# The last four weight units of each stage by token halves, and the gated-delta stages of VectorE one step earlier, in a two-layer trunk on one core

## The diff under test

It has three parts.

**1. Token halves at the end of a stage.** The last four weight units before each of the four norms go through a new function `tail`. PE takes all four units for tokens 0 to 127 first, and then all four for tokens 128 to 255. At the first boundary the four units belong to four panels, which now lie in four PSUM tiles (instead of two used in turn); at the third to two panels; at the second and the fourth to the last panel alone. DVE's `tail` adds each panel's first half (512 elements a partition), takes its statistics, aggregates, norms tile 0 and splits the next stage's first two weight units; only then it does the same for the second half. At the last norm each half is normed at once (four tiles), and the output transfers go in that order. The two lead splits, which ACT and DVE did before the norm, now stand inside it. `layer_norm(k)` becomes `norm_scale(k, t)` on ACT.

**2. `new_x` by pairs.** The tiles go by 0 and 1, 2 and 3, 4 and 5, 6 and 7, one pair for a step, on PE, ACT and DVE. PE still waits for `xlo` of the tiles up to 2y + 1 in step y.

**3. The empty step of `mix1` on DVE** moves from step 4 to behind the block's transposition: L1892 and L1898 are now in step 4, L1912 in step 5, L1919 to L1926 in step 6, and step 7 is empty.

Besides, the loop over the four MLP quarters on PE runs one round less, and the last round is written out.

```diff
             for r in range(8):
-                c, t = divmod(r, TT)
+                t, c = divmod(r, 4)
...
+            def tail(n, act, units):
+                ah, al = act
+                for t in range(TT):
+                    c = slice(t * P, (t + 1) * P)
+                    for u, buf, ks, first, opens, ends in units:
+                        if t == 0:
+                            if first is not None:
+                                pe.wait_ge(S("evacuated"), first)
+                            pe.wait_ge(S("lo_ready"), n * UNITS + (u + 1 + UNITS))
+                        o = ring[buf][:, t * WIDE:(t + 1) * WIDE]
...
+                        if t:
+                            last.then_inc(S("unit_used"), 1)
+                        elif ends:
+                            last.then_inc(S("tail"), 1)
...
-                for y, tiles in enumerate((range(0, 4), range(4, 6), range(6, 8), ())):
-                    for r in tiles:
-                        turn(r)
+                for y in range(4):
+                    turn(2 * y)
+                    turn(2 * y + 1)
                     pe.wait_ge(S("xlo"), 8 * k + 2 * y + 2)
                     yield
...
-            drive(blocks(P_OUT0, B_OUT0 + 4, "A", H, (0, 1, 0, 1), WIDE, per=1, u0=28, k0=14), 4, 28)
+            tail(P_OUT0, H, [(28 + j, j, (14, 15), B_OUT0 + (5, 6, 6, 6)[j], True, True) for j in range(4)])
...
-            drive(blocks(P_OUT1B, B_OUT1B + 4, "A", H, (0, 1, 0, 1), WIDE, per=2, u0=24, k0=12), 8, 24)
+            drive(blocks(P_OUT1B, B_OUT1B + 4, "A", H, (0, 1, 0, 1), WIDE, per=2, u0=24, k0=12), 4, 24)
+            tail(P_OUT1B, H, [(28, 0, (12, 13), B_OUT1B + 7, True, False), (29, 0, (14, 15), None, False, True),
+                              (30, 1, (12, 13), B_OUT1B + 8, True, False), (31, 1, (14, 15), None, False, True)])
...
             def new_x(k):
-                norm(0)
+                low(0)
                 norm(1)
-                for r in range(4):
-                    norm(r + 2)
-                    low(r)
+                norm(2)
+                low(1)
                 yield
-                for r in range(4, 6):
-                    norm(r + 2)
+                for r in (2, 4, 6):
+                    norm(r + 1)
                     low(r)
+                    low(r + 1)
+                    if r < 6:
+                        norm(r + 2)
...
+            def tail(k, n, b, panels, ahead=None):
+                dve.wait_ge(S("evacuated"), b + 2)
+                for t in range(TT):
+                    for x, (j, buf, u) in enumerate(panels):
+                        o, add = xres[:, t, j * WIDE:(j + 1) * WIDE], ring[buf][:, t * WIDE:(t + 1) * WIDE]
+                        if t == 0:
+                            dve.wait_ge(S("tail"), TAILS[k] + x + 1)
+                            st(tt(o, o, add, ALU.add))
+                            st.settle()
+                        else:
+                            used(n, u)
+                            tt(o, o, add, ALU.add).then_inc(S("evacuated"), 1)
+                            dve.wait_ge(S("evacuated"), b + x + 3)
+                        st(nc.vector.bn_stats(stats[:, t, j, :], o))
+                    st.settle()
+                    nc.vector.bn_aggr(...).then_inc(S("ln_var"), 1)
+                    dve.wait_ge(S("ln_in"), 32 * (k + 1))
+                    dve.wait_ge(S("ln_var"), TT * k + t + 1)
+                    if t == 0 and k < 3 and stop != 1:
+                        ln_tile(k, 0)
+                        for u in range(LEAD):
+                            split(ahead, u, WIDE)
+                    elif k == 3 or stop == 1:
+                        for c in range(4):
+                            ln_tile(k, TT * c + t)
...
                 bounded(E1[:, 4:8, :], qkv[:, 4:8, :])
                 yield
-                yield
                 dve.wait_ge(S("kq"), g1)
...
                                     Q0.rearrange("p a t -> p (a t)")).then_inc(S("X1_ready"), 1)
                 yield
+                yield
                 for lv in range(1, 7):
```

More of the change, by code:

```diff
@@ L69 @@
 HOPS_MLP = 4 * (2,) + 56 * (1,)
+TAILS = (0, 4, 5, 7)
 HC = 64
@@ L703, in body @@
                              first=b + (4 + j + 1) if q == 0 else None, end=q == UNITS - 1, ready=ready)
+                    if late:
+                        tail(n, H, [(8 * UNITS - late + q, 3, (KT - 2 * late + 2 * q, KT - 2 * late + 2 * q + 1), None, False,
+                                     q == late - 1) for q in range(late)])
                 body(0, then(new_x(k), 24))
-                with pe.Fori(1, FG) as f:
+                with pe.Fori(1, FG - 1) as f:
                     body(f)
+                body(FG - 1, late=4)
             mlp(P_MLP0, B_MLP0, 1)
@@ L922, in new_x @@
             def new_x(k):
-                for tiles in (range(0, 4), range(4, 6), range(6, 8), ()):
+                for tiles in ((0, 1), (2, 3), (4, 5), (6, 7)):
                     for r in tiles:
                         c, t = divmod(r, TT)
+                        if r == 1:
+                            norm_scale(k - 1, 1)
                         if r < 7:
@@ L1159, in mlp @@
                     body(f, True)
-                body(FG - 1, k == 0)
+                body(FG - 1, False)
             mlp(P_MLP0, B_MLP0, 0)
-            layer_norm(1)
+            norm_scale(1, 0)
+            for u in range(LEAD):
+                wide(P_L1)(u)
             st.leave_straight()
@@ L1390, in _ @@
             st.leave_straight()
-            interleave(None, (), 8, wide(P_OUT1B), (), nothing, True, begun=True, u0=24)
-            layer_norm(2)
+            interleave(None, (), 8, wide(P_OUT1B), (), nothing, False, begun=True, u0=24)
+            norm_scale(2, 0)
+            for u in range(LEAD):
+                wide(P_MLP1)(u)
             mlp(P_MLP1, B_MLP1, 1)
-            layer_norm(3)
+            norm_scale(3, 0)
+            norm_scale(3, 1)
         @block.vector
@@ L1740, in hook @@
                         add_residual(b + j, j, bufs[j], scale, stat)
-                return [per * j + per - 1 for j in range(4)], hook
+                return [per * j + per - 1 for j in range(panels)], hook
             interleave(lora_acts(), HOPS_LORA, 2 * UNITS, narrow(P_GROUPS0), (), nothing, True, True)
@@ L1755, in _ @@
             st.leave_straight()
-            interleave(None, (), 4, wide(P_OUT0), *out_hook(P_OUT0, B_OUT0 + 4, (0, 1, 0, 1), 1, 28, False, True), stop != 1,
+            interleave(None, (), 4, wide(P_OUT0), *out_hook(P_OUT0, B_OUT0 + 4, (0, 1, 0, 1), 1, 28, False, True, 0), False,
                        begun=True, u0=28)
-            layer_norm(0)
+            tail(0, P_OUT0, B_OUT0 + 4, [(j, j, 28 + j) for j in range(4)], P_MLP0)
             if stop == 1:
-                for r in range(8):
-                    ln_tile(0, r)
                 return
@@ L1782, in hook @@
                             add_residual(f_ * 8 + (b0 + j), j - 4, j - 4, mixer is not None, last)
-                    interleave(mixer, HOPS_MLP, 8 * UNITS, wide(n), [UNITS * j + UNITS - 1 for j in range(8)], hook, ahead,
-                               begun=True, wait=2)
+                    interleave(mixer, HOPS_MLP, 8 * UNITS, wide(n), [UNITS * j + UNITS - 1 for j in range(8 - last)], hook,
+                               ahead, begun=True, wait=2)
                 body(0, True, False, then(new_x(2 * k + 1), 56))
```

69 lines of the change are left out of this document (32 added, 37 removed).

## The computation

```python
D_MODEL, SEQ, DEPTH = 2048, 256, 2
D_FF = 4 * D_MODEL
DN_ALPHA = (2 * DEPTH) ** 0.25
...
def layer_norm(x, g, b):
    mu = jnp.mean(xf, axis=-1, keepdims=True)
    var = jnp.mean(jnp.square(xf - mu), axis=-1, keepdims=True)
    return ((xf - mu) * lax.rsqrt(var + LN_EPS) * g + b).astype(x.dtype)
...
def sq_relu_mlp(x, w1, w2):
    return jnp.square(jax.nn.relu(x @ w1)) @ w2
...
for layer in range(DEPTH):
    h = (attention and RWKV-7) or gated_deltanet(...)  @ w_out
    x = layer_norm(DN_ALPHA * x + h, ln1_g[layer], ln1_b[layer])
    x = layer_norm(DN_ALPHA * x + sq_relu_mlp(x, mlp_w1[layer], mlp_w2[layer]), ln2_g[layer], ln2_b[layer])
```

## Where the time went without the edit

| | us |
|---|---|
| median of 3 runs (2976.15 to 2980.04) | 2978.5 |
| the profiled execution | 2979.19 |
| its span | 2977.5 |
| PE busy in it | 2908.2 (98%) |
| DVE busy | 1843.6 (62%) |
| ACT busy | 1447.9 (49%) |

### Profiler output for the unedited kernel

How to read it: one execution, slowest core, us unless ns; L and a number is a source line. 1 busy time by engine, 2 the same in 40 slices (tenths; PEclk the granted TensorE clock), 3 DMA queues, 4 the chain that set the end, 5 groups by cost and what they waited for, 6 DMA issues and landing times.

```text
span 2977.5 us, 53693 instructions
## 1 busy us (share of the span) xinstructions
PE 2908.2 (98%) x20900; PEld 2529.5 (85%) x20900; DVE 1843.6 (62%) x2535; ACT 1447.9 (49%) x2249; POOL 15.0 (1%) x31
## 2 busy tenths in 40 slices
PE   8999999899999999999999999999999999999997
PEld 8888897788888888889889987999877888888886
DVE  5777776755555555565667666566667555455565
ACT  5544544343443434435666664466654444344442
POOL 0000000000000000000000000000000000000000
PEclk9999999999999999999999999999999999999999
DMA  7433444565555556544344444534445555555553
GB/s 266 120 115 115 119 133 147 188 204 195 186 191 191 187 191 192 194 154 135 128 135 136 142 142 142 190 130 143 139 173 181 193 191 185 195 187 191 191 188 110
DMA packets 156765, 493.82 MB, mean 166 GB/s; under 512 B 15600, under 2 KB 50416, under 8 KB 155296
## 3 DMA queue, kind: packets, MB, share of 16 engines
q1 hardware_dynamic: 153488, 475.33, 49.2%
q0 software_dynamic: 2800, 14.94, 1.3%
q10 hardware_dynamic: 288, 0.79, 0.1%
HBM read 488.89 MB, written 2.10 MB: 165 GB/s over the span
## 4 chain that ended last, share of the span: by engine, by line
PE 89%; DVE 6%; ACT 3%; issue 1%; DMA 0%; DVEq 0%; ACTq 0%; SPq 0%
PE pp L430 43%; PE mp L430 12%; PE pp L414 8%; PE mp L414 8%; PE pp L416 4%; PE mp L416 4%; DVE wl L1412 1%; PE mp L836 1%; PE mp L790 1%; PE mp L805 1%; ACT wh L904 1%; PE mp L842 1%; PE mp L782 1%; DVE xres L1499 0%; PE mp L573 0%
## 5 line engine op out<-in xcount | busy, mean ns | idle before, releaser
L1412 DVE TENSOR_TENSOR wl<-raw,wh 128x1024 fp32r<-128x1024 f32 (+1 forms) x936 | 1101.7, 1184 | 825.2 <-ACT wh L904 824.3
L904 ACT CAST wh<-raw 128x1024 fp32r<-128x1024 f32 (+1 forms) x936 | 944.7, 1018 | 887.5 <-PE pp L430 295.6
L430 PE MATMUL pp<-aT,wh 128*128 128x256 f32 x3680 | 707.6, 292 | 11.6 <-DVE wl L1412 11.6
L430 PEld LDWEIGHTS pp<-aT,wh 128*128 128x128 f32 x3680 | 575.1, 192 | 30.1 <-issue 19.7
L430 PE MATMUL pp<-aT,wl 128*128 128x256 f32 x1840 | 521.5, 283 | 0.0
L414 PE MATMUL pp<-aT,wh 128*128 128x512 f32 x1024 | 364.1, 400 | 0.5 <-issue 0.4
L430 PE MATMUL pp<-wh,hTh 128*128 128x512 f32 x896 | 358.0, 400 | 2.9 <-DVE wl L1412 1.5
L414 PE MATMUL mp<-aT,wh 128*128 128x512 f32 x1024 | 359.1, 396 | 0.0
L430 PEld LDWEIGHTS pp<-aT,wl 128*128 128x128 f32 x1840 | 353.3, 192 | 0.0
L430 PE MATMUL pp<-wh,hTl 128*128 128x512 f32 x896 | 349.5, 390 | 0.0
L430 PE MATMUL pp<-wl,hTh 128*128 128x512 f32 x896 | 349.2, 390 | 0.0
(11 more groups left out here) (307 smaller groups left out, 3051.0 us busy)
## 6 DMA issues: line engine op xcount, KB each, us to landing
raw<-in_w_dram SPq DMA_DIRECT2D x800, 512.0 KB, 3.4
raw<-in_w_dram SPq DMA_DIRECT2D x136, 384.0 KB, 3.5
ws<-in_ln_dram POOLq DMA_DIRECT2D x8, 1024.0 KB, 7.7
xres<-in_x_dram POOLq DMA_DIRECT2D x1, 2048.0 KB, 11.6
out_dram<-xres SPq DMA_DIRECT2D x8, 256.0 KB, 2.0
ws<-in_lora_dram POOLq DMA_DIRECT2D x8, 192.0 KB, 4.4
xres<-in_xt_dram POOLq DMA_DIRECT2D x2, 512.0 KB, 7.9
ws<-in_c_dram POOLq DMA_DIRECT2D x1, 576.0 KB, 7.2
```

What stands on the lines that cost most here:

```text
L430: last = mm(o, lhs, rhs, start=opens and m == 0, stop=end and kk == 1 and m == 2, skip_group_check=True)
L904: nc.scalar.copy(wh[:, q % RING, :, 0:width], raw[:, q, :, 0:width]).then_inc(S("hi_ready"), 1)
L1412: tt(wl[:, q % RING, :, 0:width], raw[:, q, :, 0:width], f(wh[:, q % RING, :, 0:width]), ALU.subtract).then_inc(S("lo_ready"), 1)
```

## Forecast, written ahead of the run

The chain of waits was taken as 89% PE, so only time in which PE stands still or runs at the lower clock could change. Terms -4.9 + 18.6 + 1.7 - 5.1 - 7.5 = +2.8 gave 2981 us against the median, range 2972 to 2991.

## Timing with the edit

About level: a run takes 0.2% more time than it did.

| | before | after |
|---|---|---|
| median, 20 runs each | 2979.74 us (2975.12 to 2984.45) | 2984.78 us (2980.92 to 2987.64) |
| ratio, 95% interval | | 1.002 [1.0014, 1.0026] |
| profiled execution | 2979.19 | 2986.79 |
| its span | 2977.5 | 2985.1 |
| PE busy | 2908.2 | 2911.0 |

The changed kernel is slower by 5.0 us, 0.2%. It was forecast at 2981 with a range of 2972 to 2991. The time lies inside the range, 3.8 above the forecast. The forecast called it no change that can be told, with 0.2% or 6 us as the bound. The measured difference stands at that bound, and 20 runs of each are enough to show it: the interval, 4.2 to 7.8 us, does not hold zero. So the changed kernel is slower, by little. The two profiled executions lie 7.6 us apart, and not all of that is the change.

What follows compares the result with a forecast made beforehand.

Steps and rivals of the forecast that it cites:

- first boundary's opening: At the first boundary, DVE does more before the first weight unit, which starts at 574.2 instead of 573.67: +0.5 us.
- second: At the second boundary, halves and fewer tiles turned open the stage at 1291.2 instead of 1295.05: -3.8 us.
- third, with PE's wait there: At the third boundary, opening at 2246.8 instead of 2248.43, with PE waiting 1.0 for units 30 and 31's tile: -1.6 us.
- nine pair waits and one more pair turned inside: Steps 1 to 3 of three boundaries: PE waits 1.8 each, 16.2, plus 2.4 for pairs turned between units: +18.6 us.
- clock: First units of the three inner stages: 4.8 us each at 1.2 GHz, half lost, 7.2 instead of 5.5: +1.7 us.
- end: Behind the last matmul, DVE's last norm step starts at 2969.2 instead of 2974.34: -5.1 us.
- part 3: In the eight gated delta groups, PE's wait for the block's transposition goes whole: -7.5 us, bounds 0 and -9.
- wait for the norm's parameters: At the first boundary, DVE asks 7 us earlier and waits 1.0 for the parameters' transfer, bounds 0 and 2.4.
- the rival of the new DVE steps turning into a wait: DVE stands in step 4 with weight splits behind it; the 7.5 are not gained: 2989, chance 0.14.
- The rival of a fall in the pair waits: Pauses of 1.8 in every 8 us lower the clock once more at each boundary, 5.1 each: 2996, chance 0.08.
- The rival of the clock that stays up: At all three inner boundaries one turn keeps 2.4 GHz; 7.2 not lost and turns faster: 2972, chance 0.10.
- The halves don't help where they stand: First half's chain waits for both halves at the end and second boundary; -5.1 and -3.8 go: 2990, chance 0.05.

Runs made afterwards that it cites:

- splits_first: Changed kernel, at the first boundary ACT casts and DVE splits the two lead units before the wait for the norm's parameters; 2982.39 us, ratio 1.0013 to the kernel before.
- pairs_ahead: Changed kernel with eight steps in `new_x` instead of four, each pair turned one weight unit ahead; 2974.25 us, ratio 0.9987 to the kernel before.
- after_again: Changed kernel run once more, unchanged, for its profile alone; profiled at 2986.24 us.
- pairs_alone: Kernel before with part 2 alone (tiles turned by pairs); 2993.71 us against 2978.55, ratio 1.0052.
- round_written: Kernel before with only the last MLP round written out on TensorE; 2979.19 us against 2978.55, ratio 1.0002.
- halves_alone: Changed kernel with `new_x` as before and part 3 undone, leaving token halves at all four norms; 2976.18 us against 2979.86, ratio 0.9986.
- before_again: Kernel before run once more, unchanged, for its profile alone; profiled at 2982.71 us.
- step_and_end: Kernel before with part 3 and the token halves at the last norm, nothing else of the change; 2966.17 us, ratio 0.9953.
- step_end_second: Part 3 and last-norm halves, plus halves at the second boundary with pairs turned one unit ahead there; 2964.78 us, ratio 0.995 to the kernel before.
- step_alone: Kernel before with part 3 alone (the empty step on VectorE moved); 2969.26 us against 2978.55, ratio 0.997.
- end_alone: Kernel before with the token halves at the last norm alone; 2977.40 us against 2979.86, ratio 0.9991.

## Looking back

### Why the prediction came out right

The sum was +2.8; the steps of it, by what the runs showed:

| step | predicted | measured |
|---|---|---|
| first boundary's opening | +0.5 | +1.6 |
| second | -3.8 | -3.7 |
| third, with PE's wait there | -1.6 | -1.3 |
| nine pair waits and one more pair turned inside | +18.6 | 9 x 1.81 + 2.4 = +18.7 |
| clock | +1.7 | (14.0 - 11.3) / 2 = +1.4 |
| end | -5.1 | -4.8 |
| part 3 | -7.5 | -8.6 in the trace, -9.3 alone |
| sum | +2.8 | +3.3 |

The mechanism is the one that was forecast: gains of the openings, of the end and of part 3, given back in nine pair waits. That the two sums lie only 0.5 apart is in part luck, since the first boundary came out 1.1 dearer and part 3 gained 1.1 more. The measured difference of 5.0 is 1.7 above the sum of the terms, and its cause is not shown (see what stays open).

**The first boundary** is the step with the largest error. The wait for the norm's parameters was taken at 1.0 with 2.4 as its upper bound, and measured 2.17. The landing did not come forward as hoped: DVE could start at 561.46, against 550.7 + 10.8 = 561.5. (The transfer was issued 0.4 later in this profile and took 10.3; that is all the credit there was.) The price of a wait that I could work out from two rows should have been taken as they gave it, 561.5 - 559.1 = 2.4, without a credit that no row showed. splits_first confirms the cause.

**The pair waits** are the main step, and it held: nine at the places named, at a cost of 1.81 each against 1.8. The idle time itself is 1.56, since 0.25 more goes into the last transposes running out. "DVE is idle and ready each time, so the wait doesn't grow" held as well, 1.56 in all nine. Part 2 alone gives the term by itself, and pairs_ahead takes it away.

**The half panel** was taken at 1.35 and measured 1.33; its addition 0.68 against 0.70.

**PE's wait before unit 30** was taken at 1.0 and measured 0.87 of idle time.

**Part 3.** The masks were to start at 1494.5, the gating at 1496.5 and the splits behind them at 1498.2. The changed kernel runs 12.6 later at this place:

```profile
1507.17 1.29 DVE L1948 TENSOR_TENSOR ws<-mp,ws 128x512 f32<-128x512 f32 x2
1509.15 1.23 DVE L1954 TENSOR_TENSOR ws<-ws 128x1024 f32<-128x1024 f32 x1 [0.69 <-ACT ws L1252]
...
1510.65 2.36 DVE L1452 TENSOR_TENSOR wl<-raw,wh 128x1024 fp32r<-128x1024 f32 x2
```

Less 12.6 that is 1494.6, 1496.6 and 1498.1. So the splits were in time, and the rival of the new DVE steps turning into a wait falls: no weight split appears as PE's releaser there. What I left out was the wait for L1898 (0.6), which went too.

**The clock.** The rival of a fall in the pair waits falls with the windows: the mean granted clock is 1.00 over the three stretches of some 30 us that hold all nine. The other three profiles with the same waits (after_again, pairs_alone, splits_first) show no fall there either. The Trainium skill, TensorE: Matmul & The Clock Gate, section "A second HAM failure mode: psum-queue depth-cycling", names brief, frequent pauses as a cause of a swinging clock; by this case's trace pauses of 1.56 us once in two units are no such cause.

The prediction took from its rows that a fall needs an idle PE of 2.8 us. The trace of before has a shorter one that it overlooked. In layer 1 PE waits 2.14 us for a weight split, outside all that the change touches, and just behind it the clock is at 1.2 GHz for 3.4 us:

```profile
1380.20:1382.30 2.10, 0.01 (x1) 0.00 (x0) 2.06 (x5) 1.68 (x2) 0.00 (x0) 1.00 0.00 0
1383.10:1386.30 3.20, 3.20 (x16) 3.20 (x16) 3.20 (x6) 3.14 (x4) 0.00 (x0) 0.50 0.54 164
```

All thirteen profiles have this wait (2.14 to 2.16 us). Ten have the fall beside it; pairs_alone, pairs_ahead and round_written do not, and round_written is 1.0 us quicker over this place than before. So a pause only 0.6 us longer than a pair wait had a fall beside it in ten of thirteen, and the rival deserved more than the 0.08 that it got.

The rival of the clock that stays up falls too: 5.8, 3.0 and 5.2 us stand at 1.2 GHz. I took 4.8 for all three, 14.4 against the 14.0 measured. For before I counted 11.0, from windows that end up to 0.2 us early; it was 11.3. So the term came out at +1.4 and not at +1.7.

**The halves don't help where they stand**: they do, at the second boundary (2.5) and at the end (4.8). At the third their gain of 1.3 goes into PE's wait before unit 30. At the first they cost 2.6, as much as they gain at the second, since four panels' halves, two splits and the parameters' wait stand one behind the other on DVE. Over the three inner boundaries the halves by themselves lose or gain nothing that can be told; the end carries them.

**What stays open.** The sum of the measured terms is +3.3. The first profiles of the two kernels differ by 7.6. Of that, 0.4 stands before the first boundary, and the rounds 4, 8 and 5, which only before ran at the quick pace, give 1.2, 0.9 and 1.7. That leaves 3.4. The second profiles differ by 3.5 (2986.24 less 2982.71), of which one quick round is 1.7, so 1.8 is left. The three parts alone give 15.2 - 9.3 - 3.7 = 2.2. The medians differ by 5.0, with 4.2 to 7.8 as the interval. The 2 us between could be quick rounds that the changed kernel has less often. The five profiles of kernels with pairs at all three boundaries had 1, 1, 2, 2 and 2 quick rounds, the eight others 4, 2, 3, 2, 3, 2, 2 and 0. That is too few to tell, so it isn't shown.

### What to carry to other kernels

A step that makes data for its own successor in the same step has no cover. Before an order "by need" replaces one that looks like it works ahead for nothing, look for the transfer from producer to user and count what of it lay beside other work; here 9 x 1.81 us did. Where a unit of work is halved to let a norm start sooner, the gain is whole where the engine that norms has nothing else to do (the end: 4.8 us), and gone where other work or a transfer stands between the halves. And of edits that come as one, each should be timed alone: part 3 and the halves at the end are 13.7 us faster together, and the pairs alone take back 15.2.

### What the runs showed that I had not expected

**Two paces of the same matmuls.** The units of the MLP's first product (16 matmuls) take either 2.77 or 2.83 us, and keep one of the two through a round of 32 units. A round differs by 1.7 us, of which the seams to its neighbours sometimes give a few tenths back. The clock is not the cause. A window in the fourth round of the two profiles of before, the quick one and then the other:

```profile
1150.00:1170.00 20.00, 20.00 (x117) 17.48 (x116) 12.02 (x11) 9.29 (x10) 0.00 (x0) 1.00 0.57 186
```

```profile
1150.00:1170.00 20.00, 20.00 (x115) 17.38 (x114) 11.96 (x10) 9.42 (x10) 0.00 (x0) 1.00 0.58 185
```

PE is busy throughout in both, at 2.4 GHz, and issues 117 matmuls in the one and 115 in the other. Quick rounds in a profile, and how far the profiled time lies from its kernel's median:

| quick rounds of 8 | kernels | profiled time less median, us |
|---|---|---|
| 0 | halves_alone | +3.6 |
| 1 | after, after_again | +2.0, +1.5 |
| 2 | pairs_alone, before_again, round_written, pairs_ahead, step_and_end, step_end_second, splits_first | +2.2, +3.5, +1.5, -0.5, +1.0, +3.4, +0.1 |
| 3 | step_alone, end_alone | +0.3, -1.7 |
| 4 | before | 0.0 |

(The two profiles of before are set against 2979.2, the median of all its 79 timed runs.) The table falls from +3.6 to 0, but its seven profiles with two quick rounds alone lie 4 us apart. So the pace is a part of the scatter of this kernel's times and not all of it; the fall of the clock in layer 1, present or absent, is another 1.0. One profile against another was 3.5 us off with no edit at all. In the 26 MLPs of the thirteen profiles the second round was never at the quick pace; the third was in eight, the last in three. What draws the pace was not found: not the program, since it changes between executions of the same one.
